# Query projection as three fp32r products, the first head's scores moved forward, ten lead steps

## The edit

The normalised activations ahead of the query projection are split into high and low fp32r parts by VectorE, tile by tile, as they are made; the split of three tiles that came after all four is gone, and the low parts of those three that the peer_u steps use are copied by ScalarE late in the query stage. The 8 query chunks are split too: the high part by ScalarE, the low part by GpSimd, two ahead of the stage and six within it. Each fp32 matmul of the projection becomes three fp32r matmuls. The scores of blocks 0 and 1 (the first head) are issued ahead of block 2, and the transposes and the copy that keep the fourth tile's activations come behind them. FIRST is 10 in place of 8, and the transposes and exponentials of the gates that were issued after half steps 4, 10 and 14 of the lead come after 8, 14 and 18. AHEAD and the end of the steps among the gates stay. Several small buffers move to other places, which is left out below.

```diff
-FIRST = 8
+FIRST = 10
...
-        hd_hi = cut(halves("hd_hi", r1_at + 4 * 4096, KD * DN), 0, KD, DN)
-        hd_lo = cut(halves("hd_lo", r1_at + 4 * (4096 + KD * DN), KD * DN), 0, KD, DN)
+        hq_hi = cut(halves("hq_hi", r1_at + 4 * 4096, KD * 512), 0, KD, 512)
+        hd_hi = hq_hi[:, :, 0:DN]
+        hd_lo = cut(halves("hd_lo", r1_at + 4 * 8192, KD * DN), 0, KD, DN)
+        gaps = cut(r1, 4096, KD, 512)[:, :, DN:512]
+        keys = gaps[:, 3, :]
+        hq_lo = h_hi[:, :, 0:512]
+        hq_full = cut(r1, 10240, KD, P)
+        h3_full = cut(gates[:, 0, :], 0, KD, P)
+        pq_hi = [cut(halves("pq_hi0", r1_at + 4 * 8192, CH), 0, CH), cut(halves("pq_hi1", r2_at + 4 * 12288, CH), 0, CH)]
...
+            def query_low(c):
+
+                if c == W_PQ:
+                    pool.wait_ge(w_lo_done, split_no(W_PQ - 1))
+                pool.wait_ge(w_hi_done, split_no(c))
+                pool.tensor_tensor(w_lo[:, c % WR, :], ring[:, c % WR, :], high_of(c).bitcast(F32),
+                                   ALU.subtract).then_inc(w_lo_done, 1)
+
+            query_low(W_PQ)
+            query_low(W_PQ + 1)
             pool.wait_ge(w_used, W_PQ)
             pool.dma_start(subk, subk_in).then_inc(subk_in_s, 16)
+            for c in range(W_PQ + 2, NCHUNK):
+                query_low(c)
...
-                elif W_GU + 2 <= c < W_LAT:
+                elif W_GU + 2 <= c < W_LAT or c >= W_PQ + 2:
                     act.wait_ge(w_used, c - 1)
+                elif c == W_PQ + 1:
+                    act.wait_ge(mixt_tr, 2 * T)
...
+                    if t in (1, T - 1) and first:
+                        high_part(W_PQ + t // 2)
...
-            act.wait_ge(h2_tr, 1)
-            act.activation(h2.rearrange("p (a b) -> p a b", a=2), ps[:, 4:6, :], ACT.Copy).then_inc(h2_ev, 1)
...
+            def query_evac(c):
+                act.wait_ge(qp_acc, c + 1)
+                if c >= 4:
+                    act.wait_ge(sk_acc, c - 3)
+                act.activation(qpT[:, c % 4, :], ps[:, c % 4, :], ACT.Copy).then_inc(qp_ev, 1)
+
+            def key_evac(c):
+                act.wait_ge(sk_acc, c + 1)
+                act.activation(scf[:, :, c * P:(c + 1) * P], ps[:, 4 + c % 4, :].rearrange("p (t n) -> p t n", t=T),
+                               ACT.Copy).then_inc(sk_ev, 1)
+
             for c in range(17):
                 if c < 16:
-                    act.wait_ge(qp_acc, c + 1)
-                    if c >= 4:
-                        act.wait_ge(sk_acc, c - 3)
-                    act.activation(qpT[:, c % 4, :], ps[:, c % 4, :], ACT.Copy).then_inc(qp_ev, 1)
-                if c >= 1:
-                    act.wait_ge(sk_acc, c)
-                    act.activation(scf[:, :, (c - 1) * P:c * P],
-                                   ps[:, 4 + (c - 1) % 4, :].rearrange("p (t n) -> p t n", t=T),
-                                   ACT.Copy).then_inc(sk_ev, 1)
+                    query_evac(c)
+                if c >= 1 and c != 2:
+                    key_evac(c - 1)
+                if c == 1:
+                    key_evac(1)
+                    act.wait_ge(h2_tr, 1)
+                    act.activation(h2.rearrange("p (a b) -> p a b", a=2), ps[:, 6:8, :], ACT.Copy).then_inc(h2_ev, 1)
+                if c % 2 and W_PQ + c // 2 + 2 < NCHUNK:
+                    high_part(W_PQ + c // 2 + 2)
+                if c == 13:
+                    act.wait_ge(w_used, NCHUNK - 1)
+                    act.wait_ge(ln_hT, 17)
+                    act.activation(hd_lo, hq_lo[:, :, 0:DN], ACT.Copy).then_inc(hd_ready, 1)
...
-                if s == 4:
+                if s == 8:
                     gate_exps(0)
-                if s == 10:
+                if s == 14:
                     slots_evac(0)
-                if s == 14:
+                if s == 18:
                     gate_exps(1)
                     gate_exps(2)
...
                     if layer == 3:
-                        shift = mod[:, 24:24 + KD]
-                        v.tensor_tensor(dst, src, over(g, n), ALU.mult)
+                        shift, at = mod[:, 24:24 + KD], slice(t * P, (t + 1) * P)
+                        full, high = h3_full if t == T - 1 else hq_full, hq_hi[:, :, at]
+                        v.tensor_tensor(full, src, over(g, n), ALU.mult)
                         v.drain()
-                        v.tensor_tensor(dst, dst, over(shift, n), ALU.add).then_inc(ln_hT, 1)
+                        v.tensor_tensor(full, full, over(shift, n), ALU.add)
+                        v.drain()
+                        v.tensor_copy(high, full)
+                        v.drain()
+                        v.tensor_tensor(hq_lo[:, :, at], full, high.bitcast(F32), ALU.subtract).then_inc(ln_hT, 1)
+                        v.drain()
                         return
...
-            for t in range(DT):
-                full = hT[:, :, t * P:t * P + P]
-                v.tensor_copy(hd_hi[:, :, t * P:t * P + P], full)
-                v.drain()
-                v.tensor_tensor(hd_lo[:, :, t * P:t * P + P], full, hd_hi[:, :, t * P:t * P + P].bitcast(F32),
-                                ALU.subtract).then_inc(hd_ready, 1)
...
             def queries(c, lo, hi):
-                wt = ring[:, (W_PQ + c // 2) % WR, :].rearrange("p (k n) -> p k n", k=KD)
+                chunk_no = W_PQ + c // 2
+                w_parts = [w.rearrange("p (k n) -> p k n", k=KD)[:, :, P * (c % 2):P * (c % 2) + P]
+                           for w in (high_of(chunk_no), w_lo[:, chunk_no % WR, :])]
                 for k in range(KD):
-                    mm = pe.matmul(ps[:, c % 4, lo:hi], wt[:, k, P * (c % 2):P * (c % 2) + P], hT[:, k, lo:hi],
-                                   start=(k == 0), stop=(k == KD - 1))
+                    for i, (w, h) in enumerate(passes(w_parts, (hq_hi, hq_lo))):
+                        mm = pe.matmul(ps[:, c % 4, lo:hi], w[:, k, :], h[:, k, lo:hi],
+                                       start=(k == 0 and i == 0), stop=(k == KD - 1 and i == 2))
                 return mm
-            chunk(pe, W_PQ)
+            pe.wait_ge(w_lo_done, split_no(W_PQ))
             pe.wait_ge(ln_hT, 16)
             queries(0, 0, DN)
             norm(3, [T - 1], xn4)
                 queries(c, DN, T * P).then_inc(qp_acc, 1)
             pe.drain().then_inc(w_used, 1)
             pe.wait_ge(out_add, 8 * T)
-            for k in range(KD):
-                mm = pe.transpose(ps[:, 4 + k // 4, P * (k % 4):P * (k % 4) + P], hT[:, k, DT * P:T * P], ident)
-            mm.then_inc(h2_tr, 1)
             pe.wait_ge(subk_in_s, 16)
             for c in range(17):
                 if 2 <= c < 16:
-                    chunk(pe, W_PQ + c // 2)
+                    pe.wait_ge(w_lo_done, split_no(W_PQ + c // 2))
                     if c >= 4:
                         pe.wait_ge(qp_ev, c - 3)
                     queries(c, 0, T * P).then_inc(qp_acc, 1)
                     if c % 2:
                         pe.drain().then_inc(w_used, 1)
-                if c >= 1:
-                    q = c - 1
+                for q in range(2) if c == 1 else range(c - 1, c) if c >= 3 else ():
                     pe.wait_ge(qp_ev, q + 1)
-                    pe.wait_ge(h2_ev, 1)
+                    if q == 2:
+                        pe.wait_ge(h2_ev, 1)
                     if q >= 4:
                         pe.wait_ge(sk_ev, q - 3)
                     for t in range(T):
                         mm = pe.matmul(ps[:, 4 + q % 4, P * t:P * t + P], qpT[:, q % 4, t * P:(t + 1) * P], subk[:, q, :],
                                        start=True, stop=True)
                     mm.then_inc(sk_acc, 1)
+                if c == 1:
+                    for k in range(KD):
+                        mm = pe.transpose(ps[:, 6 + k // 4, P * (k % 4):P * (k % 4) + P], h3_full[:, k, :], ident)
+                    mm.then_inc(h2_tr, 1)
...
-            pe.wait_ge(hd_ready, DT)
+            pe.wait_ge(hd_ready, 1)
...
-                if s == 10:
+                if s == 14:
```

More of the change, by code:

```diff
@@ L233, in build @@
         xn4 = cut(r2, 14336, 2, D)
-        gtmp = cut(r1, 10240, 2, 256)
-        keys = cut(r1, 10720, NKEYS)
+        gtmp = cut(r2, 16384, 2, 256)
         r1_at = big_at + 4 * (WR * CH + 4224 + 17312)
-        hd_hi = cut(halves("hd_hi", r1_at + 4 * 4096, KD * DN), 0, KD, DN)
-        hd_lo = cut(halves("hd_lo", r1_at + 4 * (4096 + KD * DN), KD * DN), 0, KD, DN)
+        hq_hi = cut(halves("hq_hi", r1_at + 4 * 4096, KD * 512), 0, KD, 512)
[7 more added lines that the diff above has]
+        pq_hi = [cut(halves("pq_hi0", r1_at + 4 * 8192, CH), 0, CH), cut(halves("pq_hi1", r2_at + 4 * 12288, CH), 0, CH)]
         uraw = cut(r2, 9216, UR, D)
@@ L257, in build @@
         one = [[cut(r1, CHUNK * P * (2 * b + a), CHUNK, P) for a in range(2)] for b in range(4)]
-        slotT = [gates[:, 0, 0:384], gates[:, 0, 384:768], r1[:, 10240:10624]]
```

(30 more changed lines are left out.)

## What the kernel has to compute

```python
h2 = _modulate(x, norm2_g, shift2, scale2)
x = x + gate2 * _peer(h2, w_pq, sub_keys, peer_u, peer_v)

def _peer(h, w_pq, sub_keys, peer_u, peer_v):          # PEER_HEADS 8, N_KEYS 128, PEER_TOPK 16
    qp = (h @ w_pq).reshape(b, s, PEER_HEADS, 2, PEER_HALF)      # 1024 -> 8 * 2 * 128
    sc = jnp.einsum("bshpd,hpnd->bshpn", qp, sub_keys)
    s1, i1 = lax.top_k(sc[..., 0, :], PEER_TOPK)
    s2, i2 = lax.top_k(sc[..., 1, :], PEER_TOPK)
    cand = (s1[..., :, None] + s2[..., None, :]).reshape(b, s, PEER_HEADS, PEER_TOPK * PEER_TOPK)
    top_s, top_c = lax.top_k(cand, PEER_TOPK)
    expert = i1[top_c // PEER_TOPK] * N_KEYS + i2[top_c % PEER_TOPK]
    w = softmax(top_s) * gelu(h . peer_u[expert])
    return sum of w * peer_v[expert]
```

## Where the time went without the edit

| what | value |
|---|---|
| time, median of 3 | 2594.53 us |
| the profiled execution's own time | 2594.29 us |
| its span in the trace | 2592.5 us |
| TensorE (PE) busy | 2483.3 us (96%) |
| VectorE (DVE) busy | 1728.5 us (67%) |
| ScalarE (ACT) busy | 961.5 us (37%) |
| GpSimd (POOL) busy | 381.2 us (15%) |
| mean granted TensorE clock | 0.989 of full speed |

### Its profile

The page is one execution under the profiler, slowest core; times in us unless marked ns, Lnnn a source line. Parts: engine busy times, 40 slices in busy tenths (PEclk is TensorE's granted clock), DMA queues, the critical chain, the costliest instruction groups (busy, mean ns, idle before and its releaser), DMA issues.

```text
span 2592.5 us, 37898 instructions
## 1 busy us (share of the span) xinstructions
PE 2483.3 (96%) x13765; PEld 2134.8 (82%) x13765; DVE 1728.5 (67%) x3761; ACT 961.5 (37%) x1723; POOL 381.2 (15%) x353
## 2 busy tenths in 40 slices
PE   7998979999999989999999999999999999999998
PEld 6777878777778957784599989999899989999987
DVE  5526556554226556558889977877878787877765
ACT  4325532212223546511265643333333333333332
POOL 1000210110000000100000102333233333332300
PEclk9999999999999998999999999999999999999999
DMA  4110005663222210021024568878878888887764
GB/s 188 66 49 1 1 27 186 235 222 119 81 86 77 82 69 14 1 98 73 25 66 179 224 224 284 305 274 284 284 271 284 285 282 271 286 287 252 266 194 153
DMA packets 123511, 431.43 MB, mean 166 GB/s; under 512 B 11696, under 2 KB 36528, under 8 KB 111168
## 3 DMA queue, kind: packets, MB, share of 16 engines
q1 hardware_dynamic: 74768, 241.20, 26.8%
q0 software_dynamic: 47520, 186.14, 20.5%
q10 hardware_dynamic: 1040, 1.67, 0.2%
HBM read 399.61 MB, written 29.36 MB: 165 GB/s over the span
## 4 chain that ended last, share of the span: by engine, by line
PE 81%; DVE 12%; ACT 3%; issue 2%; DVEq 1%; ACTq 1%; DMA 0%
PE ps L2235 19%; PE ps L2208 17%; PE ps L1961 10%; PE ps L1914 7%; PE ps L1818 5%; PE ps L2000 5%; PE ps L2143 4%; DVE r L1661 4%; PE ps L2194 4%; DVE r L1657 2%; PE ps L2133 1%; PE ps L1883 1%; PE ps L2078 1%; PE ps L1856 1%; ACT r L699 1%
## 5 line engine op out<-in xcount | busy, mean ns | idle before, releaser
L2208 PE MATMUL ps<-hd_hi,uT_hi 128*128 128x384 f32 x1024 | 350.1, 342 | 0.9 <-ACT uT_lo L950 0.9
L2208 PE MATMUL ps<-hd_hi,uT_lo 128*128 128x384 f32 x1024 | 346.7, 339 | 0.0
L2208 PE MATMUL ps<-hd_lo,uT_hi 128*128 128x384 f32 x1024 | 346.6, 338 | 0.0
L2235 PE MATMUL ps<-v_hi,ew_hi 128*128 128x512 f32 x768 | 319.6, 416 | 3.9 <-DVE ew_lo L1633 3.2
L2235 PE MATMUL ps<-v_hi,ew_lo 128*128 128x512 f32 x768 | 303.6, 395 | 0.0
L2235 PE MATMUL ps<-v_lo,ew_hi 128*128 128x512 f32 x768 | 301.4, 392 | 0.0
L1613 DVE TENSOR_TENSOR uT_lo<-ps,uT_hi 128x512 fp32r<-128x512 f32 x204 | 140.8, 690 | 146.4 <-ACT uT_hi L923 144.5
L923 ACT ACTIVATE uT_hi<-ps 128x512 fp32r<-128x512 f32 x256 | 152.3, 595 | 193.8 <-PE ps L2194 193.8
L2208 PEld LDWEIGHTS ps<-hd_hi,uT_lo 128*128 128x128 f32 x1024 | 192.7, 188 | 11.0
L2208 PEld LDWEIGHTS ps<-hd_hi,uT_hi 128*128 128x128 f32 x1024 | 192.8, 188 | 9.7 <-ACT uT_lo L950 1.5
L595 POOL DMA_INDIRECT big<-peer_u,r x128 | 145.4, 1136 | 333.9 <-DVE r L1718 310.3
(11 more groups left out here) (354 smaller groups left out, 5204.4 us busy)
## 6 DMA issues: line engine op xcount, KB each, us to landing
big<-wst SPq DMA_DIRECT2D x70, 1024.0 KB, 4.9
r<-peer_u SPq DMA_DIRECT2D x128, 512.0 KB
r<-peer_v SPq DMA_DIRECT2D x128, 512.0 KB
r<-wada POOLq DMA_DIRECT2D x48, 512.0 KB, 4.8
gd<-big POOLq DMA_DIRECT2D x24, 1024.0 KB, 8.3
big<-gd SPq DMA_DIRECT2D x32, 768.0 KB
x<-x_in SPq DMA_DIRECT2D x4, 512.0 KB, 6.5
xd<-x SPq DMA_DIRECT2D x4, 512.0 KB, 10.2
```

The source lines that it names most:

```text
L2208: mm = pe.matmul(ps[:, acc_bank(j), 0:DN], w[:, k, :], h[:, KD // 2 * half + k, :], start=(half == 0 and k == 0 and i == 0), stop=(half == ...
L2235: mm = pe.matmul(ps[:, 2 + 2 * t + half, :], w[:, P * t:P * t + P], vv[:, 512 * half:512 * half + 512], start=(i == 0 and n == 0), stop=(i ...
```

## Measured

Run time stayed within half a per cent, up by 0.36%.

The changed kernel takes 2602.51 us (median of 9 runs, 2600.96 to 2609.81) against 2593.79 us for the kernel before (9 runs, 2591.74 to 2600.58). The ratio is 1.0036, with a 95% interval of 1.0025 to 1.0047. The profiled execution took 2605.96 us, with a span of 2604.2 us, 11.7 us more than the span before. It is 3.5 us above the median of its kernel, so the trace shows somewhat more loss than the 8.7 us between the medians.

A forecast was written before the change was run, and what follows sets the result against it. VectorE, not TensorE, was taken to set the pace from the first scores to the end of the gates. Tops starting about 8 us sooner, net, gave 2594.5 - 8 = 2586.5 us, range 2580.5 to 2592.

The forecast's parts named there:

- about 8 us sooner: Whole kernel: tops start about 8 us sooner and everything behind shifts with them, giving 2594.5 - 8 = 2586.5 us.
- the unlikely other side: Tops: six GpSimd splits of 4.53 us run VectorE at half speed, losing 13.6 us, giving 2600 us; chance of slower 0.05.
- The start of the tops: VectorE's first round of tops, at 1172.44 us before: claimed to come about 8 us sooner, net.
- 7.0 + 2 less 0.69 + 1.22: Ahead of the tops: third block 7.0 us and fourth tile's transposes and copy about 2 move behind; last tile's split added.
- rates per head: Tops: VectorE's rounds take about 16.5 us a head, already more than two TensorE blocks and their scores.
- TensorE's saving: Query projection: fp32r blocks take 5.7 us, not 7.03; 14 full blocks free some 15 to 18 us, off the path.
- the rival cause: Experiments' rival: TensorE's stall behind the exponentials, with its clock drop, costs the time; without splits 2600 us or above; no chance given.
- the placement would shift with the lead: Gates: exponentials and slot transposes move by as many half steps as the lead grows, so everything behind shifts with it.

## Review

### Why the prediction was wrong: GpSimd's splits held VectorE, on the path

The forecast was 2586.5 us, 8 us faster, because VectorE would start its tops 8 us sooner and everything behind would shift with it. The kernel took 2602.51 us against 2593.79 us before, a ratio of 1.0036 (1.0025 to 1.0047).

**The main cause** is that GpSimd's work stopped VectorE, which sets the pace here. In the changed kernel GpSimd computes the low parts of six query chunks while VectorE works through the tops, which set the end of this stage. Each of these 4.6 us instructions held one short elementwise instruction of VectorE for 2.5 to 4.5 us, 20.99 us in all in the profiled execution (2605.96 us), and VectorE's stretch of tops grew from 145.25 to 165.91 us. With these six splits left out, and their products made with the high part instead, the tops took 148.41 us and the kernel 2590.53 us, 12.0 us less than with them. With three of them left out it took 2594.61 us. Six GpSimd subtractions put into the kernel before, with nothing else of the change, raised its time from 2593.47 to 2608.73 us.

**The step that failed** was the one that carried "about 8 us sooner" through to the end. It took the length of the tops as fixed. The prediction saw that GpSimd, idle there before, would do six splits, but left them out of the sum and kept them as the unlikely other side, at half speed for VectorE, 13.6 us and 2600 us. The mechanism was no halving of speed but a full stop: an elementwise instruction of 0.28 us took 4.74 us, to the end of the split. The trace of the kernel before shows this already, in an attention stage where GpSimd splits weights; 13 of the 16 instructions of VectorE's line L1201 take 0.77 us, the two that start during a split take 2.97 and 3.17 us, and one beside a GpSimd CAST takes 1.88 us:

```profile
327.38 4.53 POOL L544 TENSOR_TENSOR w_lo<-big,w_hi 128x2048 fp32r<-128x2048 f32 x1
...
329.30 3.17 DVE L1201 SCALAR_TENSOR_TENSOR r<-r,coef 128x528 f32<-128x528 f32 x1
...
336.56 0.77 DVE L1201 SCALAR_TENSOR_TENSOR r<-r,coef 128x528 f32<-128x528 f32 x1
```

The Trainium skill, in "SBUF — State Buffer", section "SBUF: two separate sides", says that a GpSimd instruction and a VectorE instruction with two SBUF inputs (or in a 2-port perf mode) share one pair of ports as an exclusive lock for a whole instruction, and that the other fully blocks. The trace agrees: a TENSOR_TENSOR with two SBUF inputs took 4.74 us beside a split of 4.61 us.

**The start of the tops** was right: 1163.20 in place of 1172.44 us, 9.2 us sooner, of which 1.3 us lie ahead of the first added instruction, so 8.0 where about 8 were forecast. There is some luck in the match: the terms that the prediction names for it, 7.0 + 2 less 0.69 + 1.22, come to 7.1. And it is not worth all of that. With the splits left out VectorE waited 3.47 us for the second head's scores. The prediction compared rates per head (16.5 us of tops, two blocks and their scores for TensorE) and missed this one gap: a block's scores are issued behind the next block, so after the moved scores TensorE makes the fourth tile's transposes and three blocks (2, 3 and 4), with no lead, before the second head's scores are complete.

**TensorE's saving was real and off the path**, as forecast. Two blocks of queries took from 1162.40 to 1173.7 us with the six splits left out, 5.65 us each (5.7 forecast) against 7.03 us for an fp32 block, and the first step on peer_u of the changed kernel started 20.2 us sooner (its first product at 1260.48 in place of 1280.66 us; 1.3 us of that lie ahead of the first added instruction), where 15 to 18 us were forecast. None of it came back: TensorE stood 20.77 us behind the exponentials that wait for VectorE.

**That stall was the rival cause**, with the granted clock at half (0.50) in it. It is a consequence for the most part. With the exponentials and slot transposes issued after half steps 13, 15 and 17 of the lead in place of 8, 14 and 18, and the splits kept, the longest stall fell to 10.5 us and the time only to 2598.84 us. The 3.7 us won are less than VectorE's wait of 4.85 us for the second exponentials, which had gone. The prediction held that the placement would shift with the lead and cost nothing more; it cost 1.8 us more than before (4.85 against 3.08 us).

**The ledger** by the two profiles: -9.2 (start, -8.0 from the change), +20.7 (holds), +1.9 (of which 1.8 are the wait for exponentials), -1.6 (rest), together +11.7 us of span. The medians lie 8.7 us apart. What stays open is why executions of one kernel differ by up to 10 us. Two sources show in the profiles. The same row ahead of the first added instruction starts anywhere from 1087.46 to 1090.77 us in the four profiles of the changed kernel and its variants. And the same six splits cost VectorE 20.99 us in one and 15.70 us in another, by the point of the round at which each began. But the kernel without them varied by 10 us too, and that was not followed up.

### What to carry to other kernels

Idle GpSimd is no free place for elementwise work while VectorE sets the pace. Look in the trace at hand for VectorE instructions that ran beside a GpSimd one, and compare their durations with the median of their line. Then price each such instruction at its full length on VectorE's path, less what VectorE can do of work that is not held (between 0.9 and 4.5 us for each one here). Before work is moved to an idle engine, ask what it shares with the engine on the path, and put such a hold into the sum, not beside it. When a first item is brought forward, check also when the second is ready, since the consumer may just wait there.

### What the runs showed of the hardware that was not expected

- Which VectorE instructions are held depends on the kind. MAX8, FIND_INDEX8 and MATCH_REPLACE8 on 128x136 fp32 ran beside a GpSimd subtraction at their usual 0.3 us, and so did a TENSOR_TENSOR with one input in PSUM (0.42 us, started 0.13 us into a split). A TENSOR_TENSOR with both inputs in SBUF took 4.33 or 4.74 us, and a TENSOR_SCALAR of only 128x16 took 4.64 us. The same section of the Trainium skill names as held, in its words, a "DVE op in a 2-port perf mode, or with two SBUF inputs"; the trace agrees on the two-input ones, and for the TENSOR_SCALAR it shows the hold, not the mode.
- A hold is no wait in the profile. It is part of the held instruction's duration, so VectorE looked busier (1758.0 in place of 1728.5 us, of which the eight holds are 28.6) and the list of waits did not show it; the maximum against the median of one line did (4.74 against 0.28 us).
- GpSimd's subtraction of 128x2048 took 4.60 us with two different inputs and 3.60 us with the same tensor as both.
